# Eight gate tiles move from the attention into the block of sums, and the attention runs in turns of three tiles for two heads

**Profile.** The page is one execution under the profiler, slowest core; times in us unless marked ns, Lnnn a source line. Parts: engine busy times, 40 slices in busy tenths (PEclk is TensorE's granted clock), DMA queues, the critical chain, the costliest instruction groups (busy, mean ns, idle before and its releaser), DMA issues.

```text
span 1950.1 us, 34530 instructions
## 1 busy us (share of the span) xinstructions
PE 1873.0 (96%) x14209; PEld 1746.6 (90%) x14209; DVE 1074.3 (55%) x1786; ACT 609.6 (31%) x831; POOL 770.3 (40%) x656
## 2 busy tenths in 40 slices
PE   7999999999999999989899898999999999999997
PEld 5779999999999998989899898999999999987775
DVE  4468878775888566455555545458414211153333
ACT  4344444443333343323232232311213211132223
POOL 2220000004555655444454444434767443444442
PEclk9999999999999999999999999999999999999999
DMA  9983453545444445232222323243486666544333
GB/s 343 374 274 104 116 156 115 147 120 141 108 108 108 125 138 165 65 97 75 70 75 70 90 55 97 65 139 94 139 272 222 212 200 197 152 133 151 108 108 131
DMA packets 335256, 275.91 MB, mean 141 GB/s; under 512 B 10211, under 2 KB 276895, under 8 KB 333823
## 3 DMA queue, kind: packets, MB, share of 16 engines
q1 hardware_dynamic: 320447, 242.51, 41.7%
q0 software_dynamic: 5632, 16.78, 2.5%
q10 hardware_dynamic: 9072, 15.10, 2.4%
HBM read 252.56 MB, written 22.26 MB: 141 GB/s over the span
## 4 chain that ended last, share of the span: by engine, by line
PE 83%; DVE 11%; issue 2%; DMA 1%; ACT 1%; POOL 1%; DVEq 0%; SPq 0%; ACTq 0%; POOLq 0%
PE acc L2055 45%; PE ps L2621 9%; PE ps L2105 7%; PE acc L2105 7%; PE ps L2068 1%; PE acc L2039 1%; PE ps L2375 1%; DVE qiT L1358 1%; PE ps L2250 1%; PE ps L2391 1%; DVE q_lo L1362 1%; DVE q_hi L1361 1%; POOL wlo L693 1%; PE acc L2612 1%; PE ps L2561 1%
## 5 line engine op out<-in xcount | busy, mean ns | idle before, releaser
L693 POOL TENSOR_TENSOR wlo<-raw,whi 128x512 fp32r<-128x512 f32 (+1 forms) x492 | 632.3, 1316 | 895.0 <-ACT whi L824 894.7
L2055 PE MATMUL acc<-act_hi,whi 128*128 128x260 f32 (+1 forms) x2560 | 561.5, 294 | 5.9 <-DVE act_lo L1296 2.5
L2055 PE MATMUL acc<-act_hi,wlo 128*128 128x260 f32 (+1 forms) x2560 | 548.7, 289 | 0.0
L2055 PE MATMUL acc<-act_lo,whi 128*128 128x260 f32 (+1 forms) x2560 | 548.5, 289 | 0.0
L824 ACT CAST whi<-raw 128x2048 fp32r<-128x2048 f32 (+1 forms) x123 | 221.2, 1798 | 772.7 <-PE acc L2055 587.3
L2055 PEld LDWEIGHTS acc<-act_hi,whi 128*128 128x128 f32 x2560 | 406.7, 190 | 23.2 <-issue 16.2
L2055 PEld LDWEIGHTS acc<-act_lo,whi 128*128 128x128 f32 x2560 | 405.4, 190 | 0.7
L2055 PEld LDWEIGHTS acc<-act_hi,wlo 128*128 128x128 f32 x2560 | 404.4, 190 | 0.0
L1376 DVE TENSOR_TENSOR op_lo<-raw,op_hi 128x1024 fp32r<-128x1024 f32 x90 | 109.7, 1221 | 38.9 <-ACT op_hi L933 38.9
L933 ACT CAST op_hi<-raw 128x1024 fp32r<-128x1024 f32 x90 | 94.2, 1051 | 111.1 <-PE ps L2105 37.2
L2621 PE MATMUL ps<-whi,act_hi 128*128 128x512 f32 x256 | 101.7, 397 | 0.0
(11 more groups left out here) (402 smaller groups left out, 3322.2 us busy)
## 6 DMA issues: line engine op xcount, KB each, us to landing
raw<-in_w_in SPq DMA_DIRECT2D x75, 1024.0 KB, 5.8
ring<-in_w_ada SPq DMA_DIRECT2D x32, 1024.0 KB, 10.4
raw<-in_w_in SPq DMA_DIRECT2D x60, 512.0 KB, 4.6
raw<-in_w_a_proj SPq DMA_DIRECT2D x16, 1024.0 KB, 10.1
gate_unit<-in_w_ada SPq DMA_DIRECT2D x16, 1024.0 KB, 7.0
raw<-in_w_out SPq DMA_DIRECT2D x16, 1024.0 KB, 5.1
big<-mb_dram SPq DMA_DIRECT2D x8, 1040.0 KB, 9.6
raw<-in_w_b_proj SPq DMA_DIRECT2D x16, 512.0 KB, 4.1
```

The costliest lines, as they stand in the source:

```text
L693: return nc.gpsimd.tensor_tensor(wlo[p][:, a:b], raw[p][:, a:b], whi[p][:, a:b].bitcast(F32), ALU.subtract)
L2055: last = mm(o, w, x[:, k, s], start=(k == 0 and n == 0), stop=(k == kt - 1 and n == 2))
```

**Old kernel.**

| what | before |
|---|---|
| median of 3 runs | 1953.98 us (1951.19 to 1958.31) |
| profiled execution, its own time | 1951.91 us |
| its span | 1950.1 us |
| PE busy | 1873.0 us (96%) |
| PE weight load busy | 1746.6 us (90%) |
| VectorE busy | 1074.3 us (55%) |
| GpSimd busy | 770.3 us (40%) |
| ScalarE busy | 609.6 us (31%) |
| chain that ended last | PE 83%, DVE 11%, issue 2% |
| granted TensorE clock, mean | 0.992 of full |
| DMA | 275.91 MB, 141 GB/s over the span |

**Reference program.**

```python
h, gate = _modulate(x, c, g_norm, w_ada, b_ada)
z = h @ w_in                     # 2048 x 13456 columns
q, k, v, qi, ki, wi, ga, u, gb, ma, mb = split(z)
idx, valid = _indexer_topk(qi, wi, ki, q_pos, topk)   # 128 of 512 keys, samples 256 of 2049
attn = _gathered_attention(q, k_sel, v_sel, valid)    # 16 heads of 128, 4 heads of keys
pool, _ = _pool_mixer(u, prev, pos0, w_pool, s_pool)
a = (attn * silu(ga)) @ w_a_proj
b = (pool * silu(gb)) @ w_b_proj
m = sigmoid(ma) * a + sigmoid(mb) * b
x = x + gate * (m @ w_out)
```

**Change tried.**

- The block of sums gets four more pairs: the gate tiles of the heads 0, 1, 3, 5, 7, 9, 11 and 13. They are stored in DRAM and read back through two buffers (`gate_in`) as their heads need them. The heads 2, 4, ..., 14 and 15 keep a gate tile in the attention.
- The attention's 24 tiles run in turns of three for two heads, unrolled. Logits, transposes, values and count products stand between quarters of a tile (`between`, part 0 to 3) and no longer between whole tiles.
- The count product `totals` waits for the evacuation of the values before it and not for the low parts of the probabilities; its operands are rounded to fp32r.
- Four of the eight PSUM banks of the block are used in another order (`SWAPPED`), the first tile of the output product of the attention starts on its high parts (`hi_first`), and some rounds of the samples' choice are spread otherwise over the tail's tiles.

```diff
@@ -72,13 +72,21 @@
 PLAIN = 6
 FILL = 4
 TAIL_TILES = 8 + FILL
-Q_A, Q_B, Q_C, Q_D, Q_E, Q_F2, Q_G, Q_END = 3, 12, 16, 32, 38, 46, 54, 62
-N_A, N_B, N_C, N_D, N_E, N_F2, N_G = 3, 12, 14, 30, 36, 44, 52
-G_PAIRS, B_PAIRS, A_PAIRS = 4, (KT - PLAIN) // 2, (KT - FILL) // 2
+Q_A, Q_B, Q_C, Q_D, Q_E, Q_F2, Q_G, Q_END = 3, 12, 16, 28, 34, 42, 50, 58
+N_A, N_B, N_C, N_D, N_E, N_F2, N_G = 3, 12, 14, 26, 32, 40, 48
+HEAD_TILES = [(C_Q, 0)]
+for _i in range(HEADS // 2 - 1):
+    HEAD_TILES += [(C_Q, 2 * _i + 1), (C_Q, 2 * _i + 2), (C_GA, 2 * _i + 2)]
+HEAD_TILES += [(C_Q, HEADS - 1), (C_GA, HEADS - 1)]
+OWN_GATE = [h for c, h in HEAD_TILES if c == C_GA]
+BLOCK_GATE = [h for h in range(HEADS) if h not in OWN_GATE]
+assert len(HEAD_TILES) == 2 * (Q_D - Q_C)
+G_PAIRS, B_PAIRS, A_PAIRS = 8, (KT - PLAIN) // 2, (KT - FILL) // 2
 PAIRS = G_PAIRS + B_PAIRS + A_PAIRS
-MB_ROW, MA_ROW, GB_ROW = 0, KT, 2 * KT
+MB_ROW, MA_ROW, GB_ROW, GA_ROW = 0, KT, 2 * KT, 2 * KT + 8
 KH = KT // 2
 OPS = 7 * PAIRS
...
@@ -393,12 +405,18 @@
     def pair_tile(i, x):
+        if i < 4:
+            return C_GB + P * (2 * i + x), GB_ROW + 2 * i + x
         if i < G_PAIRS:
-            return C_GB, GB_ROW, 2 * i + x
+            k = 2 * (i - 4) + x
+            return C_GA + P * BLOCK_GATE[k], GA_ROW + k
         i -= G_PAIRS
-        if i < B_PAIRS:
-            return C_MB, MB_ROW, PLAIN + 2 * i + x
-        return C_MA, MA_ROW, FILL + 2 * (i - B_PAIRS) + x
+        n = PLAIN + 2 * i + x if i < B_PAIRS else FILL + 2 * (i - B_PAIRS) + x
+        return (C_MB + P * n, MB_ROW + n) if i < B_PAIRS else (C_MA + P * n, MA_ROW + n)
+    def head_tile(n):
+        return Q_C + n // 2, n % 2
     def tail_tile(n):
...
@@ -432,6 +449,13 @@
     def slot_freed(n):
         return max(m for m in range(n) if SLOTS[m] == SLOTS[n]) + 1
+    SWAPPED = {3: 5, 4: 6, 5: 3, 6: 4}
+    BANK = [n % 8 if n < OPS // 2 // 8 * 8 else SWAPPED.get(n % 8, n % 8) for n in range(OPS)]
+    def bank_user(n):
+        return max((m for m in range(n) if BANK[m] == BANK[n]), default=None)
     def halves(ap):
...
@@ -521,9 +545,17 @@
         sp.wait_ge(S("ki_ready"), 3)
         sp.dma_start(out["kidx_p"].rearrange("(t p) d -> p t d", p=P), kitok[:]).then_inc(S("out_front"), 16)
         sp.dma_start(out["kidx_s"], kistok[:]).then_inc(S("out_front"), 16)
-        for h in range(2):
-            load(Q_C + h, 0, cols(w_in, C_Q + P * h))
-            load(Q_C + h, 1, cols(w_in, C_GA + P * h))
+        def load_head(n):
+            c, h = HEAD_TILES[n]
+            load(*head_tile(n), cols(w_in, c + P * h))
+        def load_gate_in(k):
+            if k >= 2:
+                sp.wait_ge(S("attn_evac"), BLOCK_GATE[k - 2] + 1)
+            sp.dma_start(gate_in[k % 2][:], mb_dram[GA_ROW + k]).then_inc(stage_landed[5 + k % 2], 16)
+        for n in range(4):
+            load_head(n)
         sp.wait_ge(S("kv_evac"), 8)
...
@@ -537,9 +569,17 @@
         sp.dma_start(rank_consts[:], t["k_rank"]).then_inc(S("tables_landed"), 16)
         sp.dma_start(step_bits[:], t["k_bits"].bitcast(U32)).then_inc(S("tables_landed"), 16)
         sp.dma_start(page_of[:], t["page_table"].rearrange("b (n o) -> (b n) o", o=1)).then_inc(S("tables_landed"), 16)
-        with sp.Fori(2, HEADS) as h:
-            load(Q_C + h, 0, cols(w_in, C_Q + P * h))
-            load(Q_C + h, 1, cols(w_in, C_GA + P * h))
+        sp.wait_ge(S("out_front"), 6 * 16)
+        for x in range(2):
+            sp.wait_ge(gate_stored[x], GATES_STORED)
+        load_gate_in(0)
+        load_gate_in(1)
+        for n in range(4, len(HEAD_TILES)):
+            load_head(n)
+            if n == 7:
+                load_gate_in(2)
+            if n >= 8 and n % 3 == 2 and (n + 1) // 3 < len(BLOCK_GATE):
+                load_gate_in((n + 1) // 3)
         def load_tail(n):
             if n < TAIL_TILES:
...
@@ -753,13 +791,14 @@
         key_high(0).then_inc(S("head_hi"), 1)
         pool.wait_ge(S("head_hi"), 1)
         key_low(0).then_inc(S("parts_ready"), 1)
-        lo(Q_C + 1, 0)
-        pool.wait_ge(S("out_front"), 6 * 16)
-        head_parts(0)
-        with pool.Fori(1, HEADS - 1) as h:
-            lo(Q_C + h, 1)
-            lo(Q_C + h + 1, 0)
-            head_parts(h)
+        for i in range(HEADS // 2):
+            lo(*head_tile(3 * i + 2))
+            if i == 0:
+                pool.wait_ge(S("out_front"), 6 * 16)
+            head_parts(2 * i)
+            lo(*head_tile(3 * i + 3))
+            head_parts(2 * i + 1, last=(i == HEADS // 2 - 1))
+            lo(*head_tile(3 * i + 4))
         def sample_rows_of_cache(samples):
...
@@ -1055,23 +1090,22 @@
         block_relu(4, width=1)
-        def prob_high():
+        def prob_high(h):
+            act.wait_ge(S("attn_T"), h + 1)
             nc.scalar.copy(prob_hi[:, 0:512], ps[:, 0, :])
             nc.scalar.copy(prob_hi[:, 512:1024], ps[:, 1, :])
             nc.scalar.copy(prob_hi[:, 1024:1152], ps[:, 2, 0:P])
             nc.scalar.copy(probT[:, 1152:1280], ps[:, 2, P:2 * P]).then_inc(S("pt_act"), 1)
-        def body_c(h, first=False):
-            q = Q_C + h
-            hi(q + 1, 0)
-            if not first:
-                act.wait_ge(S("attn_T"), h)
-                prob_high()
-            hi(q + 1, 1)
-            act.wait_ge(unit_done[1], q + 1)
-            if not first:
-                act.wait_ge(S("sga_ready"), h)
-            nc.scalar.activation(halves(ebuf[:]), accv[1], ACT.Tanh, scale=0.5).then_inc(S("ega_ready"), 1)
+        def own_gate(h):
+            k = OWN_GATE.index(h)
+            q, p = head_tile(HEAD_TILES.index((C_GA, h)))
+            act.wait_ge(unit_done[p], q + 1)
+            if k:
+                act.wait_ge(S("sga_ready"), k)
+            nc.scalar.activation(halves(ebuf[:]), accv[p], ACT.Tanh, scale=0.5).then_inc(S("ega_ready"), 1)
+        def probabilities(h):
             act.wait_ge(S("nm_ready"), h + 1)
             for b in range(4):
                 bank, c = S_AT[b]
@@ -1084,18 +1118,26 @@
                 a = prob[:, OFF[b]:OFF[b] + (b + 1) * P]
                 last = nc.scalar.activation(a, a, ACT.Copy, scale=rq[:, b:b + 1])
             last.then_inc(S("prob_ready"), 1)
-            if not first:
-                act.wait_ge(S("attn_evac"), h)
-                act.dma_start(att_dram[bass.ds(h - 1, 1)].rearrange("o p n -> (o p) n"), silu_ga[:, (h + GATED - 1) % GATED, 0:SEQ]
-                              ).then_inc(S("att_stored"), 16)
-        body_c(0, first=True)
-        with act.Fori(1, HEADS) as h:
-            body_c(h)
-        act.wait_ge(S("attn_T"), HEADS)
-        prob_high()
-        act.wait_ge(S("attn_evac"), HEADS)
-        act.dma_start(att_dram[HEADS - 1], silu_ga[:, (HEADS - 1) % GATED, 0:SEQ]).then_inc(S("att_stored"), 16)
+        def store_head(h):
+            act.wait_ge(S("attn_evac"), h + 1)
+            act.dma_start(att_dram[h], silu_ga[:, h % GATED, 0:SEQ]).then_inc(S("att_stored"), 16)
+        for i in range(HEADS // 2):
+            hi(*head_tile(3 * i + 2))
+            if i:
+                own_gate(2 * i)
+            probabilities(2 * i)
+            if i:
+                store_head(2 * i - 1)
+            hi(*head_tile(3 * i + 3))
+            prob_high(2 * i)
+            hi(*head_tile(3 * i + 4))
+            if i == HEADS // 2 - 1:
+                own_gate(HEADS - 1)
+            probabilities(2 * i + 1)
+            store_head(2 * i)
+            prob_high(2 * i + 1)
         def pool_high(j):
...
@@ -1597,12 +1640,21 @@
         step(v.memset(qSm[:], 0.0))
-        def evac(h, hp1):
-            dve.wait_ge(S("attn_pv"), hp1)
-            dve.wait_ge(S("sga_ready"), hp1)
-            sga = silu_ga[:, (h + GATED) % GATED, 0:SEQ]
-            v.scalar_tensor_tensor(sga, ps[:, 3, :], 0.5, sga, ALU.mult, ALU.mult).then_inc(S("attn_evac"), 1)
+        def evac(h):
+            dve.wait_ge(S("attn_pv"), h + 1)
+            out_h = silu_ga[:, h % GATED, 0:SEQ]
+            gate = out_h
+            if h in OWN_GATE:
+                dve.wait_ge(S("sga_ready"), OWN_GATE.index(h) + 1)
+            else:
+                k = BLOCK_GATE.index(h)
+                dve.wait_ge(stage_landed[5 + k % 2], 16 * (GI_BASE[k % 2] + k // 2 + 1))
+                if h:
+                    dve.wait_ge(S("att_stored"), 16 * h)
+                gate = gate_in[k % 2][:, 0:SEQ]
+                v.tensor_scalar(sgaS[:, h, :], gate_in[k % 2][:, SEQ:TOK], 0.5, None, ALU.mult)
+            v.scalar_tensor_tensor(out_h, ps[:, 3, :], 0.5, gate, ALU.mult, ALU.mult).then_inc(S("attn_evac"), 1)
...
@@ -1615,10 +1667,14 @@
             wide = [P, 3, KEYS]
             step(v.tensor_tensor(over[:], scores[:].unsqueeze(1).broadcast_to(wide),
                                  bounds.unsqueeze(2).broadcast_to(wide), ALU.is_ge))
-            v.tensor_reduce(count3, over[:], AX.X, ALU.add).then_inc(S("count_ready"), 1)
+            step(v.tensor_reduce(count3, over[:], AX.X, ALU.add))
```

(175 more changed lines are left out.)

**Effect.** New time over old: 0.9667, so faster.

| what | before | after |
|---|---|---|
| median | 1953.8 us (1951.19 to 1958.31) | 1890.94 us (1887.8 to 1893.18) |
| ratio of the times, 95% interval | | 0.9667 [0.9651, 0.9684] |
| span of the profiled execution | 1950.1 us | 1886.0 us |
| PE busy | 1873.0 us (96%) | 1845.5 us (98%) |
| VectorE busy | 1074.3 us (55%) | 1108.7 us (59%) |

The change made the kernel 62.9 us faster (3.2% of the median before). The prediction was 1903 us with 1893 to 1919 as its range: the direction held and the waits went as forecast, and the time came out 2 us under the range. The profiled execution of the kernel after is the fastest of its four (1887.8 us at a clock of 0.998, the others at 0.994 or 0.995), so the others have some low clock that its trace does not show.

The account below looks back on a forecast made before the run. TensorE was taken as the limit in both changed stages. From 1953.98 us, 11.8 us for the moved tiles and 39.2 us of waits came off, -51 us in sum, giving 1903 us, between 1893 and 1919.

Parts of the forecast that it names:

- The block, -11.8 us: Block of sums and attention: eight gate tiles leave the attention (-92.2 us), four pairs join the block (+80.4 us): -11.8 us.
- the 39.2 us for the waits of the count product: Attention: TensorE's 15 waits for the probabilities' low parts ahead of the count product go, taking off 39.2 us.
- twice 5.1 us of attention products: Attention: a turn of two heads is three tiles and twice 5.1 us of products, 44.9 us for 61.6.
- The thinnest place: Odd head: VectorE's low parts, 9.4 us after the query tile, should just fit; if late, 8 to 16 us come back.
- The way to slower: Attention: the unrolled VectorE, ScalarE and GpSimd chain misses quarters, a turn takes 52 us, ending about 1960 us; slower 0.03.
- Stored and read-back gates, count products in one pass, the tile that starts on its high parts: Gate traffic under 80 GB/s in the attention, a small risk; the other two with fewer loop ends give 1 to 3 us.

**Why the prediction had the direction right and was 12 us short.**

The prediction took 51 us off: 11.8 us for eight tiles that go through the block, and 39.2 us for the waits of the count product. Measured are 62.9 us.

- **Main cause of the outcome.** The count product no longer waits for VectorE's low parts of the probabilities. With this one wait changed in the kernel before, and nothing else, the kernel took 1902.23 us in place of 1955.18: 53 us of the 63. The trace had 39.2 us of it as waits, in 15 heads of 2.6 us. The other 14 us are what the stops cost beyond their length, in a low clock behind some of them and in about 0.3 us at each. In the new order, where every other stop is down to 0.20 us by itself, the same wait put back costs 27 us (1918.17 against 1890.94).
- **The block, -11.8 us: right.** The block of sums became 80.3 us longer (80.4 forecast) and eight tiles of 11.53 us (92.2 us) left the attention. The kernel with the changed wait alone (1902.23 us) and the full change (1890.94 us) are 11.3 us apart. Two more stops differ between them and nearly cancel: one of 3.7 us for the first rotated query is new, and one of 3.1 us at the end of the attention is gone.
- **The step that failed: the 39.2 us for the waits of the count product.** The prediction took as their worth what the list of waits shows, and that list holds only the idle time; removed from the kernel before, they were worth 53 us. What the term left out above all is the low clock behind the stops. Five of the heads before took 32.3 us at a granted clock of 0.95, beside others of 30.8 us at 1.00 with the same work; the prediction took 30.80 us as the period of all of them. With the stops kept, and filled by products that nobody reads, the kernel took 1944.68 us against 1955.18: about 10 us are the clock's alone. The Trainium skill (TensorE: Matmul & The Clock Gate, section Part 1: The HAM clock gate) says that the clock is half when TensorE has not been busy, and that activity releases it. The trace agrees in the direction, with 0.50 behind a stop of 3.06 us where the attention's products stand between whole tiles, but ten of the fifteen stops of 2.6 us in the kernel before were followed by a full clock. The clock's loss was to be read ahead of time: the kernel's mean was 0.992, and the pieces of 48 products in the chain stood at 5.83 and at 7.4 us.
- **Also mis-sized: "twice 5.1 us of attention products", in a turn of 44.9 us.** These are the logits, transposes, values and count of one head. They measured 4.81 us a head (44.18 us less three tiles of 11.52, halved). The 5.1 us were what was left of a head's 30.80 us after the tiles and the wait, and so held the cost of stopping and starting again, about 0.3 us a head, some 5 us in all (the same 0.3 us as under the main cause). With the wait put back into the kernel after, a turn grew by 3.57 us for 2.85 us of stops, which is the same cost seen from the other side.
- **The thinnest place: right.** VectorE was forecast to be just in time in the odd heads. It ends the low parts 0.5 us ahead of the values, and no full turn shows a wait.
- **The way to slower did not come.** The forecast for it was that the unrolled chain between the engines misses quarters of tiles and a turn takes 52 us. No full turn was over 44.2 us. It was a fair rival: with the attention's products between whole tiles the same three tiles took 1925.36 us, 34.4 us more than with them between quarters, in turns of 47.4 to 50.1 us. So over half of the gain hangs on that placement.
- **Stored and read-back gates, count products in one pass, the tile that starts on its high parts.** The new traffic, up to 97 GB/s in a turn, shows in no wait of TensorE's. All behind the attention became 0.9 us shorter. These parts were not tried apart.

What stays open: why stops of 2.6 us lowered the clock in five of fifteen heads of the kernel before, and behind only the first of eight in the kernel after with the wait put back. The runs do not settle it.

**What to carry to other kernels.**

Where the busiest engine waits, its list of waits can fall short of what the waits cost. Here 39.2 us were listed and 53 gained in one kernel, and 22.4 us were listed and 27 lost in another. Look at the granted clock of each period and compare periods with equal work before sizing the gain.

Ask of each semaphore that a product waits for whether its operands need it. Here the count product stood behind the signal for the low parts, which comes after the evacuation that it did need, and the one line was worth nearly five times the eight moved tiles. But measure such a line in both orders of the work: a reordering can shorten the same stops, and then the two gains do not add up.

Work that frees TensorE's time is only worth it if the chain of the other engines still fits between its pieces, and placing short products between quarters of a tile bought that room here.
